# Attention of a two-layer trunk with its weight products formed once per layer and kept in DRAM, and two smaller reorderings

### What does this kernel compute?

```python
# per layer, x is (tokens, 1024), 4 heads of 256, mem is (256, 1024)
x = x + m @ w_mix_out
q = (rmsnorm(x, g_xattn) @ w_q).reshape(n, t, 4, 256)
s = einsum('nthd,nmhd->nhtm', q, mem_k)          # mem_k = mem @ w_mk
p = softmax(s * 256 ** -0.5, axis=-1)
o = einsum('nhtm,nmhd->nthd', p, mem_v)          # mem_v = mem @ w_mv
x = x + o.reshape(n, t, 1024) @ w_xo
up = causal_dwconv(rmsnorm(x, g_ffn) @ w_up, width 3)
fa, fb = split(up); x = x + (silu(fa) * fb) @ w_down
```

### What does the change do?

It has three parts.

1. Attention is regrouped. In each even pass, behind the key and value units, TensorE multiplies the query weights of each head by that head's keys (`mq`, from new transposed units "qt"), and later the values of each head by the output weights (`xp`). The results are 8 units of bf16 that go to DRAM (`ms_d`, `xv_d`) and are loaded into the ring in both passes of the layer. The scores then take the normed activations and "ms", the residual takes the turned softmax weights and "xv". The prompt's query projection, `values` and the copies of both are gone. The values are computed with channels on partitions. The samples keep the old form with "q" and "xw".
2. In the last pass SyncE issues the 8 stores of half 0, then the copies for the width-31 convolution, then the 8 stores of half 1; before it issued all 16 stores first. The halves lie at other places in the buffer.
3. In odd passes GpSimd runs the two parts of the samples' FFN convolution behind two different units instead of one.

```diff
@@ order of the ring's units
+            if 1 <= o <= 4:
+                add("qt", o - 1)
...
-    for k in ("mx", "q", "x"):
+    for k in ("mx", "xw", "ms", "q", "xv") if p == 0 else ("mx", "ms", "xw", "xv"):
@@ TensorE, even passes, behind kv unit o = 1 to 4
+                            for i in range(4):
+                                ps = single((q, "mq", hd, i), (A, "mq", hd, i))
+                                for b in range(2):
+                                    d0 = (2 * i + b) * 128
+                                    for kc in range(2):
+                                        ins = pe.matmul(ps[:, b * 256:(b + 1) * 256], qw[:, kc * 1024 + d0:kc * 1024 + d0 + 128], KT[:, 2 * hd + kc, :], start=(kc == 0), stop=(kc == 1))
@@ TensorE, even passes, between the merge's projection and the scores
+                    for i in range(4):
+                        xw = wt("xw", i)
+                        for j in range(4):
+                            ps = single((q, "xp", i, j), (V if j % 2 else A, "xp", i, j))
+                            for a in range(4):
+                                hm = (j % 2) * 4 + a
+                                for fc in range(2):
+                                    c = 2 * (hm // 2) + fc
+                                    ins = pe.matmul(ps[:, a * 128:(a + 1) * 128], VF[:, c, (hm % 2) * 128:(hm % 2 + 1) * 128], tile(xw, (j // 2) * 8 + c), start=(fc == 0), stop=(fc == 1))
@@ scores(t)
-                    for h in range(4):
-                        for dc in range(2):
-                            j = 2 * h + dc
-                            ins = pe.matmul(ps[:, h // 2, (h % 2) * 256:(h % 2 + 1) * 256], QB[:, j, t * 128:(t + 1) * 128], KT[:, j, :], start=(dc == 0), stop=(dc == 1))
+                    for hp in range(2):
+                        for kc in range(8):
+                            w.wait_ge(*E.at(V, "h", 2, t // 4, kc))
+                            ins = pe.matmul(ps[:, hp, :], HB[:, kc, t * 128:(t + 1) * 128], wt("ms", 2 * hp + kc // 4)[:, (kc % 4) * 512:(kc % 4 + 1) * 512], start=(kc == 0), stop=(kc == 7))
@@ TensorE, attention
-                for j in range(8):
-                    proj1("q", 0, j, HB, (A, "q", 0, j))
...
-                values(0)
-                scores(5)
...
+                for t in range(1, 8):
+                    scores(t)
+                    if t > 2:
+                        turn(t - 3)
+                    if t == 4:
...
+                            sample8("q", hsm, "qS", (A, "qS"))
...
+                            sample8("xw", lambda kc: QS[:, kc * 64:(kc + 1) * 64], "xS", (V, "xS"))
...
                 for u in range(4):
-                    free("q", u)
+                    free("ms", u)
+
+                w.wait_ge(*E.at(A, "pt", 3))
                 for o in range(8):
-                    proj1("x", 0, o, MB, (V, "x", 0, o), ready=lambda kc: (A, "o", 0, kc))
+                    proj1("xv", 0, o, PT, (V, "x", 0, o))
+                    if o in (0, 1, 3):
+                        turn(5 + (0, 1, 3).index(o))
@@ VectorE (columns j = 1, 3; ScalarE the same for j = 0, 2), even passes; then norm(2, 1), the maxima
+                    for i in range(4):
+                        w.wait_ge(*(E.at(f"d_xv{i % 2}", q, i - 2) if i > 1 else E.at(f"d_ms{i % 2}", q, i + 2)))
+                        for j in (1, 3):
+                            w.wait_ge(*E.at(P, "xp", i, j))
+                            dve.tensor_copy(OUTU[i % 2][:, j * 512:(j + 1) * 512], bank("xp", i, j)).then_inc(*E.up(V, "xp", i, j))
@@ SyncE, even passes
+                    for i in range(4):
+                        w.wait_ge(*E.at(A, "xp", i, 2))
+                        w.wait_ge(*E.at(V, "xp", i, 3))
+                        sp.dma_start(out=xv_d[l, i], in_=OUTU[i % 2]).then_inc(*E.up(f"d_xv{i % 2}", q, i, by=16))
@@ SyncE, last pass (the copies into SH stand between the two)
                 if q == 3:
-                    for h in range(2):
-                        for c in range(8):
...
+                    final_columns(0)
+                    w.wait_ge(*E.at(V, "h", 5, 1, 7))
...
+                if q == 3:
+                    final_columns(1)
@@ GpSimd, FFN
-                    if p == 1 and u % 4 == 0 and u:
-                        conv_ffn(u // 4 - 1)
+                    if p == 1 and u % 4 < 2 and u > 3:
+                        conv_ffn(u // 4 - 1, (1 - u % 4,))
```

More of the change, by code:

```diff
@@ L43, in layer_units @@
         out += [("g", o, 0), ("y", o), ("g", o, 1), ("kv", o)]
-    out += [("mx", i) for i in range(4)] + [("q", i) for i in range(4)] + [("x", i) for i in range(4)]
+    out += [("mx", i) for i in range(4)] + [("q", i) for i in range(4)] + [("xw", i) for i in range(4)] + [("qt", i) for i in range(4)]
     out += [("up", i) for i in range(22)] + [("dn", i) for i in range(11)]
@@ L176, in emit_program @@
     o_mk = dout("o_mk", [NL, 128, 8, 256])
-    o_mv = dout("o_mv", [NL, 128, 2, 1024])
+    o_mv = dout("o_mv", [NL, 128, 8, 256])
     o_as = dout("o_as", [NL, 128, 4, NS, 34])
@@ L217, in emit_program @@
         KT = KVU.bitcast(BF16)[:, 0:2048].rearrange("p (c m) -> p c m", c=8)
-        VT = KVU.bitcast(BF16)[:, 2048:4096].rearrange("p (c f) -> p c f", c=2)
+        VF = KVU.bitcast(BF16)[:, 2048:4096].rearrange("p (c m) -> p c m", c=8)
+        OUTU = [WU.bitcast(BF16)[:, 12 * WB + i * 2048:12 * WB + (i + 1) * 2048] for i in range(2)]
         USX = KVU[:, :].rearrange("p (c s r) -> p c s r", c=4, s=NS)
@@ L271, in emit_program @@
         BR = (0, 2, 3, 1)
+        FY = [[MRf[:, o + i * 512:o + (i + 1) * 512] for o in b for i in range(4)] for b in ((2048, 6144), (4096, 0))]
         VW = (0, 1, 2, 4)
@@ L621, in tensor_program @@
                         for b in range(2):
[L622 to L625, removed]
+                            ins = group(ps[:, b * 256:(b + 1) * 256], lambda kc: tile(kw, b * 8 + kc), lambda kc: MEMB[:, kc, :], 8)
                         ins.then_inc(*E.up(P, "kv", o))
                         free("kv", o)
+                        if 1 <= o <= 4:
+                            hd = o - 1
+                            qw = wt("qt", hd)
+                            w.wait_ge(*E.at(V, "kvc", hd))
+                            for i in range(4):
[4 more added lines that the diff above has]
+                                        ins = pe.matmul(ps[:, b * 256:(b + 1) * 256], qw[:, kc * 1024 + d0:kc * 1024 + d0 + 128], KT[:, 2 * hd + kc, :], start=(kc == 0), stop=(kc == 1))
+                                ins.then_inc(*E.up(P, "mq", hd, i))
+                            free("qt", hd)
                     elif o < 2:
@@ L699, in turn @@
                     ins.then_inc(*E.up(P, "pt", t))
-                def values(h):
-                    w.wait_ge(*E.at(A, "pt", 4 * h + 3))
-                    for j in range(8):
[L704 to L709, removed]
-                    proj1("q", 0, j, HB, (A, "q", 0, j))
-                    if j == 2:
-                        ones_half(P, A, A, q, 2, 1)
-                        if p == 0:
-                            ones_sample(P, A, q, 2)
@@ L716, in tensor_program @@
[L716 to L728, removed]
+                scores(0)
@@ new lines, in tensor_program @@
+                if p == 1:
+                    ones_half(P, A, A, q, 2, 1)
+                for t in range(1, 8):
[3 more added lines that the diff above has]
+                    if t == 4:
+                        if p == 0:
+                            w.wait_ge(*E.at(V, "hS", 2))
+                            sample8("q", hsm, "qS", (A, "qS"))
+                            for u in range(4):
+                                free("q", u)
+                        else:
+                            w.wait_ge(*E.at(A, "oS"))
+                            sample8("xw", lambda kc: QS[:, kc * 64:(kc + 1) * 64], "xS", (V, "xS"))
+                            for u in range(4):
+                                free("xw", u)
@@ L740, in tensor_program @@
-                values(1)
-                if p == 1:
-                    w.wait_ge(*E.at(A, "oS"))
+                    proj1("xv", 0, o, PT, (V, "x", 0, o))
+                    if o in (0, 1, 3):
+                        turn(5 + (0, 1, 3).index(o))
+                w.wait_ge(*E.at(A, "pt", 7))
                 for o in range(8):
-                    proj1("x", 1, o, MB, (V, "x", 1, o), (lambda kc: QS[:, kc * 64:(kc + 1) * 64]) if p == 1 else None, (V, "xS"), lambda kc: (A, "o", 1, kc))
+                    proj1("xv", 1, o, PT, (V, "x", 1, o))
@@ L745, in tensor_program @@
                     if o % 2:
-                        free("x", o // 2)
+                        free("xv", o // 2)
                     if o == 2:
@@ L1075, in scalar_program @@
                         act.copy(SQf[:, (o % 2) * 512:(o % 2 + 1) * 512], bank("kv", o)).then_inc(*E.up(A, "kv", o))
+                        if 1 <= o <= 4:
+                            hd = o - 1
+                            if hd > 1:
```

(115 more changed lines are left out.)

41 lines of the change are left out of this document (17 added, 24 removed).

### Where does the old version spend its time?

One profiled execution on the slowest core, in us unless ns is written; L12 is line 12 of the kernel. 1 busy time (PEld: TensorE's weight loads), 2 busy tenths in 40 slices (PEclk: granted clock), 3 DMA queues, 4 the chain that ended last, 5 costly groups with the idle time before them and its releaser, 6 DMA issues.

```text
span 2931.8 us, 44343 instructions; the slowest of 8 cores (2922.0 to 2931.8 us)
## 1 busy us (share of the span) xinstructions
PE 2750.5 (94%) x17052; PEld 1322.5 (45%) x17052; DVE 1568.1 (53%) x1713; ACT 1049.9 (36%) x1677; POOL 633.8 (22%) x761
## 2 busy tenths in 40 slices
PE   7899998999999998999999999889997999989996
PEld 3445544444444444444444455434443444444443
DVE  3854444674364444787257444557535544447952
ACT  3432235443142126444133222644433321364431
POOL 2220000342111000266013100014401100003651
PEclk9999999999999999999999999999999999999998
DMA  9655543687879543445773655338759574333441
GB/s 211 135 121 101 102 79 51 101 144 173 175 119 170 83 71 62 78 65 111 174 174 66 147 98 97 52 64 143 154 93 221 101 158 74 65 80 59 72 88 61
DMA packets 97245, 321.97 MB, mean 110 GB/s; under 512 B 12624, under 2 KB 15184, under 8 KB 96016
## 3 DMA queue, kind: packets, MB, share of 16 engines
q0 software_dynamic: 62064, 225.73, 46.6%
q1 hardware_dynamic: 34976, 93.41, 10.2%
HBM read 497.07 MB, written 30.49 MB: 180 GB/s over the span
## 4 chain that ended last, share of the span: by engine, by line
PE 75%; DVE 10%; issue 4%; POOL 4%; ACT 3%; SPq 2%; DMA 1%; DVEq 0%; POOLq 0%; ACTq 0%
PE PS L335 46%; PE PS L825 10%; PE PS L657 7%; PE PS L342 3%; DVE WU L1288 2%; DVE WU L1291 2%; ACT WU L1100 2%; POOL MR L1800 1%; PE PS L350 1%; PE PS L640 1%; SPq L1915 1%; PE PS L337 1%; DVE HB L1261 1%; POOL KVU L1816 1%; DVE RX L1288 1%
## 5 line engine op out<-in xcount | busy, mean ns | idle before, releaser
L335 PE MATMUL PS<-HB,RING 128*128 128x512 bf16 x6432 | 1482.6, 382 | 47.8 <-DVE WU L1288 21.8
L335 PEld LDWEIGHTS PS<-HB,RING 128*128 128x128 bf16 x6432 | 526.0, 98 | 630.0 <-issue 72.1
L1699 POOL DMA_DIRECT2D RING<-wall x364 | 199.0, 549 | 1841.2 <-PE PS L337 462.5
L1288 DVE SCALAR_TENSOR_TENSOR WU<-PS,PP,WU 128x1023 f32<-128x1023 f32 x352 | 450.2, 1280 | 115.1 <-ACT HF L1182 95.6
L1291 DVE TENSOR_TENSOR WU<-PS,WU 128x1024 f32<-128x1024 f32 (+1 forms) x144 | 176.3, 1224 | 435.4 <-PE PS L335 229.3
L825 PE MATMUL PS<-MR,RING 128*128 128x512 bf16 x1408 | 314.4, 379 | 3.7 <-POOL MR L1800 3.7
L1063 ACT ACTIVATE WU<-PS 128x1024 f32<-128x1024 f32 x128 | 131.0, 1023 | 512.8 <-PE PS L335 256.7
L1291 DVE TENSOR_TENSOR RX<-RX,PS 128x512 f32<-128x512 f32 (+1 forms) x160 | 122.8, 791 | 344.4 <-PE PS L825 123.5
L1177 ACT ACTIVATE WU<-PS,PP 128x1024 f32<-128x1024 f32 x176 | 210.8, 1201 | 253.0 <-POOL MR L1800 105.7
L337 PE MATMUL PS<-HS,RING 128*128 128x64 bf16 x1472 | 284.9, 194 | 0.0
L335 PE MATMUL PS<-MR,RING 128*128 128x512 bf16 x1024 | 246.9, 379 | 0.0
(11 more groups left out here) (244 smaller groups left out, 2497.0 us busy)
## 6 DMA issues: line engine op xcount, KB each, us to landing
RING<-wall POOLq DMA_DIRECT2D x364, 512.0 KB, 6.7
RX<-WU SPq DMA_DIRECT2D x128, 131.5 KB, 10.1
RING<-ckT POOLq DMA_DIRECT2D x32, 512.0 KB, 8.1
RING<-cvN POOLq DMA_DIRECT2D x32, 512.0 KB, 9.0
RX<-xpT SPq DMA_DIRECT2D x16, 512.0 KB, 16.7
xmid<-RX SPq DMA_DIRECT2D x16, 512.0 KB, 6.6
WU<-xmid SPq DMA_DIRECT2D x16, 512.0 KB, 10.3
RX<-xmid SPq DMA_DIRECT2D x16, 512.0 KB, 16.3
```

Of the source, the lines that this page charges most:

```text
L335: ins = pe.matmul(ps[:, h, :], lhs(kc), rhs(kc)[:, hs(h)], start=(kc == 0), stop=(kc == nk - 1))
L1288: return dve.scalar_tensor_tensor(out=out, in0=in0, scalar=scalar, in1=in1, op0=op0, op1=op1)
L1699: pool.dma_start(out=RING[s][:, :], in_=src).then_inc(*E.up(f"w{s}", name, by=16))
```

### What were the times without the change?

| | |
|---|---|
| time, median of 3 runs | 2934.18 us (2933.41 to 2982.24) |
| profiled execution, its own time | 2933.3 us |
| span of its slowest core, core 7 | 2931.8 us |
| spans of the 8 cores | 2922.0 to 2931.8 us |
| mean granted TensorE clock | 0.983 to 0.986 |
| PE busy | 2750.5 us, 94% of the span |
| DVE, ACT, POOL busy | 53%, 36%, 22% |
| chain that ended last | PE 75%, DVE 10%, issue 4%, POOL 4%, ACT 3% |
| HBM read, written | 497.07 MB, 30.49 MB |

### Did it help?

Run time went down by 0.96%.

The changed kernel takes 2902.2 to 2905.9 us against 2933 to 2934 us before. The ratio is 0.9904, 95% interval 0.9886 to 0.9922, so about 28 us faster.

The account below looks back on a forecast made before the run. The prediction took TensorE to bound the kernel where the change acts, its work plus its holes: -25 - 36 + 22 + 8 - 13 - 4 = -48 us, so 2886 us, range 2862 to 2916.

Parts of the forecast that it names:

- the sum had 31: Attention's share of the forecast gain in us: 25 less work and 36 of holes hidden, less 22 for loads and 8 for stores.
- Work: TensorE, all passes: query projection, old scores and values (177 us) replaced by new scores, key and value products; net 25 us less.
- The softmax waits: Attention, all four passes: score tiles with a turn three tiles later hide the softmax, about 9 us less each, 36 in all.
- Stores of the value products: Even passes: value products wait for their own stores, 6.6 us each, through two staging buffers; about 4 us twice, 8 added.
- Loads of the value products: Attention, four passes: xv units load only after the last scores free the slots of ms; some 22 us added.
- The last pass's copies: Last pass: the convolution waits 14.3 us for its copies; with eight stores fewer in front, 13 us should go.
- GpSimd's split: FFN convolution split into two parts: perhaps 4 us less.

### Why was the prediction too high on the gain, point by point?

The prediction gave 2886 us: 25 us less work, 36 us of waits in attention gone, 22 us back for loads of the value products, 8 us back for their stores, 13 us from the last pass's copies, 4 us from GpSimd's split, 48 us in all. The kernel gained 28 us (ratio 0.9904, interval 0.9886 to 0.9922), and 31.8 us on its median core.

**Main cause.** Attention's own share came out at about 18 us on the median core (the other two parts alone left first row to last matmul at 2891.6 us, the whole change at 2873.9), where the sum had 31. It falls short because in the two even passes TensorE stands while the value products are stored: their four units pass through two staging buffers, and the copies of the third and fourth wait until the first and second have landed in DRAM. With four buffers, in a region idle at that time, and no other change, those two attention stages fell by 11.3 and 9.1 us and the kernel took 2883 to 2885 us instead of 2906.

- **Work, 25 us less: right.** Query projection, old scores and values (177.3 us) gave way to scores of 119.5, key products of 15.3 and value products of 17.2 us, 25.3 us less. The key products show in the gates, 188.4 to 195.4 us in each even pass.
- **The softmax waits, 36 us gone: too much.** The waits that the trace names at queries, turns, values and outputs were 37.7 us in all four passes (3.5 + 24.4 + 4.4 + 5.4) and 8.2 stayed at the turns, so 29.5 went. The term took 9 of the 11.6 us in which TensorE stood in pass 0's attention, four times over, which is nearly all of these waits, as if the turns would wait no more.
- **Stores of the value products, 8 us: the step that failed most.** TensorE waited 16.8 us for them, and four buffers gave back 20.4 us (11.3 + 9.1); the scores behind the hole had also run at a granted clock of 0.50. The store was taken at 6.6 us, the median of another stage. In pass 0 of the slowest core the two stores that a copy waited for, on their way beside weight loads, landed after 10.4 and 13.9 us, and the waits came as a chain: third copy behind the first store, fourth behind the second.
- **Loads of the value products, 22 us: the wait was right, its price was not.** The trace has 24.1 us in four holes, each with some 2.6 us of half clock behind it (1.7 on the first eight matmuls, 0.9 on the next sixteen instructions). When, with four buffers, the odd passes' loads were also moved under the scores, the odd stages gave back 4.6 to 4.9 us each, not 8, because 1.3 us for the score units and 2.3 us for a turn were hidden under the hole.
- **The last pass's copies, 13 us: too much.** The wait for them is gone on the slowest core (14.3 us before), but the stage fell by 8.6 us on the median core. Of the eight cores, four showed that wait (8.3 to 14.3 us) and a fifth 1.2 us; the other three had none. One core's profile was read for all. And a second wait stood beside it: VectorE waits for the stores of the final outputs themselves, 3.5 to 19.5 us before (19.5 on core 0) and 6.0 to 11.1 after. With attention as before and only the two small parts made, the wait for the copies was gone everywhere, but the stage's median fell by only 3.7 us: on five cores VectorE waited 14.7 to 19.2 us for those stores and the stage stayed at 243.5 to 248.2 us, on three it waited 4.0 to 5.7 and the stage took 233.6 to 235.4. What sets when these stores land stays open.
- **GpSimd's split, 4 us: far too little.** The odd passes' FFN fell from 177.7 and 178.4 to 171.3 and 171.2 us, 13.6 in all, and with the convolution put back whole it was 178 again. The 4 us had no row behind it. The trace before has TensorE waiting 17.1 us in these two stages for VectorE, the last link of the chain of GpSimd, ScalarE and VectorE, and 5.2 after. ScalarE's wait for GpSimd fell from 105.7 to 70.4 us over the whole span, but a good part of it turned into waits for VectorE (89.7 to 113.5 us).
- **Not foreseen, 7 to 8 us more.** Pass 2 needs 3.9 us more between its convolution and its gates, and the even FFN stages 1.6 and 2.0.

The sum stood nearer to the time than its terms by chance, since the error on the split (9.6 us) and those on all other terms together (48 - 31.8 + 9.6 = 26 us) had opposite signs. The slowest core gained 4 us less than the median one (27.4 against 31.8). The store wait differs between cores (attention of pass 0 took 94.6 to 95.0 us before and 91.4 to 97.5 after), but it is not shown to be the reason: with four buffers that stage took 82.5 to 85.4 us, and the slowest core still gained 4 us less (48.3 against 52.4). That stays open.

The load times can be set beside the Trainium skill, "DMA: Bandwidth & Descriptors", section "Anatomy of one DMA — SWDGE (gpsimd) path", which fits one transfer at about 2.0 us plus its bytes at 436 GB/s. By that page 512 KB would take an estimated 3.2 us. The trace comes near it for the score units (3.7 us) and not for the value units (6.9 us), four of which are asked for at once, at the moment when they are needed.

### What carries over to other kernels?

A round trip through DRAM costs little bandwidth (here 25 MB more on 528) and much latency: count the staging buffers against the time that a store takes to land beside the loads of that stage, and look at what a stalled copy holds (here PSUM). In a ring with fixed slots a unit can load only after the last use of the unit a full ring earlier, so write the slot numbers beside the order of use; moving one unit forward can make another late. Of two orders that cured the hole before the value units, one put the samples' output weights ahead of the merge's weights, which then came 5.4 us late, and the kernel took the same time; the other put them behind the merge's weights and gained 4.6 to 4.9 us a pass. When an engine off the critical path feeds a chain of three others, judge its delays by the length of the whole stage and by where each wait goes when one of them shrinks: here, by the split alone, 34 us less waiting for GpSimd became 21 us more for VectorE and 14 us of time.

### What did the runs show of the hardware that was not expected?

A hole of 5.7 us in TensorE's work cost more than its length: the eight matmuls behind it took 3.57 us instead of 1.89 at a granted clock of 0.50, the lower of its two levels (1.2 GHz, not 2.4). Over attention of pass 0 the granted clock was 0.90 with both holes and 0.96 with the one before the value units alone.

Work of two other engines got in each other's way in pass 2. VectorE, core 2, the same addition of 1038 columns, and GpSimd's multiplications beside it, after the change:

```profile
1470.61 4.53 POOL L1794 TENSOR_TENSOR MR<-KVU,PP 128x496 f32<-128x496 f32 x4
...
1471.71 4.54 DVE L1305 TENSOR_TENSOR WU<-WU 128x1038 f32<-128x1038 f32 x1 [3.75 <-ACT WU L960]
```

and before it:

```profile
1489.83 4.50 POOL L1758 TENSOR_TENSOR MR<-KVU,PP 128x496 f32<-128x496 f32 x4
...
1493.43 2.00 DVE L1291 TENSOR_TENSOR WU<-WU 128x1038 f32<-128x1038 f32 x1 [3.75 <-ACT WU L942]
```

GpSimd starts its four multiplications 1.1 us ahead of the addition after the change and 3.6 us ahead of it before, and the addition ends 1.1 us after them in both. The Trainium skill, "SBUF — State Buffer", section "SBUF: two separate sides", says that GpSimd and a VectorE operation with two SBUF inputs take a shared pair of ports in turn, the later one blocked for the whole instruction. The two rows agree, and show that the addition stood through the rest of all four multiplications and not of one. It would account for 2.5 of the 3.9 us that this stretch grew; it was not tested by itself.
